# Key latents accumulated in five banks at once, the rotary key in two products, and six second-layer units loaded earlier

### What does this kernel compute?

```python
def mla_mixer(h, cos, sin, w_in, ...):            # h = rms_norm(x), 512 x 2048
    proj = h @ w_in                               # 2048 -> 512 + 512 + 64 + 2048
    c_q, c_kv, k_rope, gate = jnp.split(proj, [512, 1024, 1088], axis=-1)
    q  = (rms_norm(c_q, g_qa) @ w_q_up).reshape(B, S, 16, 192)
    kv = (rms_norm(c_kv, g_kva) @ w_kv_up).reshape(B, S, 16, 256)
    k_nope, v = jnp.split(kv, [128], axis=-1)
    k = concat([k_nope, broadcast(k_rope)])       # one rotary key of 64 for all heads
    ...                                           # norms, rotation, causal attention
    return (o * jax.nn.silu(gate)) @ w_o
# layer 0: x = x + mla_mixer(...)
# shared k, v = rms_norm(x) @ w_kv                ("kvw": 2048 x 1024)
# layer 1: x = x + swa_mixer(...)                 ("bin": 2048 x 4096, "wob": 2048 x 2048)
```

### What was edited?

The weights of the key latents come by rows of the contraction: 16 units of 128 x 576 (the 512 latent columns and the 64 rotary ones once) in place of ten of 128 x 1024. For each unit the four latent chunks get their three products and the rotary chunk two, all five accumulating in banks of their own over the 16 units. The rotary products take as stationary operand the high parts in 64 columns and the low parts beside them in 64 more, times the high part and times the low part of the input; the two halves of the result are then swapped by ScalarE and added by VectorE. The input of the key path comes in nine parts, the first two of one chunk of 128 rows each, by turns with the weights. The query-latent chunks use banks 6 and 7, and what follows from the key latents (parts, squares, sums, rotary key) is done during the query latents. The residual is loaded into x1 and added in place, with one wait for all four loads. In the space won, six units of layer 1 are loaded behind wo units 9, 10, 13, 16, 19 and 22, once the attention's outputs are done; the ring of 22 then begins with the seventh unit. The loads of the rows that the squares are taken from come later.

```diff
-XK_UNITS, XK_CH = 8, 2
+XK_PARTS = (0, 1, 2, 4, 6, 8, 10, 12, 14, KD)
+XK_UNITS = len(XK_PARTS) - 1
+CKV_W = LORA + ROPE
...
-XK_AFTER = {0: (0, 1, 2, 3), 1: (4, 5, 6, 7)}
+XK_AFTER = {0: 0, 1: 1, 2: 2, 4: 3, 5: 4, 6: 5, 8: 6, 10: 7, 12: 8}
 EARLY_AFTER = (12, 15, 18, 21, 24, 27)
-XQ_AFTER = {8: (0, 1), 9: (2, 3)}
+EXTRA_AFTER = (9, 10, 13, 16, 19, 22)
+EXTRA = len(EXTRA_AFTER)
+XQ_AFTER = {9: (0,), 10: (1,), 11: (2,), 13: (3,)}
...
-        add("ckv", 2 * KL + 2)
+        add("ckv", KD)
...
+        x1, extra_b, x1_tok, xb, x1_sq, acc_1, acc_own, kb_h, kb_l, kv_half, end = place(
...
 
         def latent_bank(j):
-            return bank[j % KL]
+            return bank[j]
+
+        rope_bank, sums_bank, tables_bank = bank[KL], bank[5], bank[2:6]
...
             def residual(m):
 
                 sp.wait_ge(s_used, used(unit("vup", 2 * GROUPS_A - 1)))
-                sp.dma_start(x_res[:, 4 * m:4 * m + 4, :], io["x_res"][:, 4 * m:4 * m + 4, :]).then_inc(s_res[m], 16)
-
-            def load_plain(u):
-
-                if u >= RING:
-                    sp.wait_ge(s_used_b, u - RING + 1)
-                elif u >= RING_B:
-                    sp.wait_ge(s_used, used(last_a(u - RING_B)))
-                elif u < 3:
-                    sp.wait_ge(s_of, (6, 11, 16)[u])
-                elif u == 3:
+                sp.dma_start(x1[:, 4 * m:4 * m + 4, :], io["x_res"][:, 4 * m:4 * m + 4, :]).then_inc(s_res, 16)
+
+            def load_extra(u):
+
+                sp.wait_ge(s_pv, A_HEADS)
+                name, i = plan.plain[u]
+                sp.dma_start(plain(u), io[name][i]).then_inc(s_extra, 16)
+
+            def load_plain(v):
+
+                if v >= RING:
+                    sp.wait_ge(s_used_b, EXTRA + v - RING + 1)
+                elif v >= RING_B:
+                    sp.wait_ge(s_used, used(last_a(v - RING_B)))
+                elif v < 3:
+                    sp.wait_ge(s_of, (6, 11, 16)[v])
+                elif v == 3:
                     sp.wait_ge(s_cql, KL)
-                elif u == 4:
+                elif v == 4:
                     sp.wait_ge(s_sc, 2 * A_HEADS)
-                elif u == 7:
+                elif v == 7:
                     sp.wait_ge(s_pv, A_HEADS)
-                name, i = plan.plain[u]
-                sp.dma_start(plain(u), io[name][i]).then_inc(ld_b[u % RING], 16)
+                name, i = plan.plain[EXTRA + v]
+                sp.dma_start(plain(EXTRA + v), io[name][i]).then_inc(ld_b[v % RING], 16)
...
-                sp.dma_start(raw(r, UW), io[name][i]).then_inc(ld[plan.slot[r]], 16)
-                for n in XK_AFTER.get(r, ()):
-                    sp.dma_start(xk_raw[:, XK_CH * n:XK_CH * n + XK_CH, :], io["xk"][n]).then_inc(ld_b[n], 16)
-                if (name, i) == ("ckv", 2):
+                width = CKV_W if name == "ckv" else UW
+                sp.dma_start(raw(r, width), io[name][i]).then_inc(ld[plan.slot[r]], 16)
+                if r in XK_AFTER:
+                    n = XK_AFTER[r]
+                    a, b = XK_PARTS[n:n + 2]
+                    sp.dma_start(xk_raw[:, a:b, :], io["xk"][a // 2][:, a % 2 * S:(a % 2 + b - a) * S]
+                                 ).then_inc(ld_b[n], 16)
...
+                if name == "wo" and i in EXTRA_AFTER:
+                    load_extra(EXTRA_AFTER.index(i))
...
             def latents_high(j):
 
-                out_ready(N_CKV + j)
+                act.wait_ge(s_used, used(unit("ckv", KD - 1)))
                 copy(c_hi[:, j, :], latent_bank(j)[:, :], gains[:, G_KVA + j:G_KVA + j + 1]).then_inc(s_ch, 1)
-                if j >= 2:
-                    act.wait_ge(s_sum, j - 1)
-                square(sq_c[:, j % 2, :], latent_bank(j)[:, :]).then_inc(s_sqc, 1)
+                square(sq_c[:, j, :], latent_bank(j)[:, :]).then_inc(s_sqc, 1)
+
+            def rotary_halves():
+
+                copy(kr_t1[0:ROPE, :], rope_bank[ROPE:P, :])
+                copy(kr_t1[ROPE:P, :], rope_bank[0:ROPE, :]).then_inc(s_krd, 1)
+
+            def rotary_squares():
+
+                act.wait_ge(s_krd, KRU)
+                square(kr_sq[0:ROPE, :], kr_t2[0:ROPE, :]).then_inc(s_krsq, 1)
...
+                if name == "ckv":
+                    rest(low(r)[:, 0:LORA], raw(r, LORA), high(r)[:, 0:LORA])
+                    rest(high(r)[:, CKV_W:CKV_W + ROPE], raw(r, CKV_W)[:, LORA:CKV_W],
+                         high(r)[:, LORA:CKV_W]).then_inc(s_lo, 1)
+                else:
+                    rest(low(r), raw(r, UW), high(r)).then_inc(s_lo, 1)
 
...
+            def rotary_joined():
+
+                dve.wait_ge(s_krd, KRX)
+                nc.vector.tensor_tensor(kr_t2[:, :], rope_bank[:, :], kr_t1[:, :], ALU.add).then_inc(s_krd, 1)
+                dve.wait_ge(s_krd, KRU)
+                nc.vector.tensor_scalar(krg[:, :], kr_t2[:, :], gains[:, G_KR:G_KR + 1], None,
+                                        ALU.mult).then_inc(s_krd, 1)
 
...
@@ -1440,11 +1482,11 @@
             for j in range(KD):
                 n = N_WO + j
                 splits(end_wo(j))
-                if j % 4 == 0:
-                    dve.wait_ge(s_res[j // 4], 16)
+                if j == 0:
+                    dve.wait_ge(s_res, 64)
 
                 dve.wait_ge(s_used, out_count(n))
-                link(nc.vector.tensor_tensor(x1[:, j, :], bank[n % 2][:, WIN:2 * WIN], x_res[:, j, :], ALU.add))
+                link(nc.vector.tensor_tensor(x1[:, j, :], bank[n % 2][:, WIN:2 * WIN], x1[:, j, :], ALU.add))
...
-            def latent_rows(j, first, last):
-
-                for k in range(first, last):
-                    r = unit("ckv", latent_unit(j, k // 8))
-                    if k % 8 == 0:
-                        latent_weights[j] = weights(r)
-                    w_hi, w_lo = latent_weights[j]
-                    cols = slice(k % 8 * P, (k % 8 + 1) * P)
-                    mm = three(latent_bank(j)[:, :], w_hi[:, cols], w_lo[:, cols], xk_hi[:, k, :],
-                               xk_lo[:, k, :], k == 0, k == KD - 1)
-                    if k % 8 == 7:
-                        mm.then_inc(s_used, 1)
-
-            latent_weights = {}
-            for n in range(XK_UNITS):
-                pe.wait_ge(s_xl, n + 1)
-                latent_rows(0, XK_CH * n, XK_CH * n + XK_CH)
-            latent_rows(1, 0, KD)
+            def latent_row(k):
+
+                r = unit("ckv", k)
+                w_hi, w_lo = weights(r)
+                for j in range(KL):
+                    cols = slice(j * P, (j + 1) * P)
+                    three(latent_bank(j)[:, :], w_hi[:, cols], w_lo[:, cols], xk_hi[:, k, :], xk_lo[:, k, :],
+                          k == 0, k == KD - 1)
+                both = w_hi[:, LORA:LORA + P]
+                nc.tensor.matmul(rope_bank[:, :], both, xk_hi[:, k, :], start=k == 0, stop=False)
+                nc.tensor.matmul(rope_bank[:, :], both, xk_lo[:, k, :], start=False,
+                                 stop=k == KD - 1).then_inc(s_used, 1)
+
+            for k in range(KD):
+                if k in XK_PARTS:
+                    pe.wait_ge(s_xl, input_count("xk", XK_PARTS.index(k)))
+                latent_row(k)
+
+            pe.wait_ge(s_xl, len(INPUTS))
             pe.wait_ge(s_cst, 16)
-            latent_sums(0)
-            latent_rows(2, 0, KD)
-            latent_sums(1)
-            latent_rows(3, 0, KD)
-            latent_sums(2)
-            pe.wait_ge(s_sqc, 1)
-            pe.wait_ge(s_pd, 1)
-            latent_rows(KL, 0, KD)
-            latent_sums(3)
-
-            pe.wait_ge(s_xl, XK_UNITS + XQ_UNITS)
             for j in range(KL):
                 window_chunk(N_CQ + j, rows_of("cq", j), inputs)
+                if j < 2:
+                    latent_sums(2 * j)
+                    latent_sums(2 * j + 1)
                 if j == 2:
                     pe.wait_ge(s_lat, 1)
+                    pe.wait_ge(s_cl, KL)
+                    pe.wait_ge(s_krd, KRU)
                     spread_tables()
...
-        "ckv": np.ascontiguousarray(standing(np.concatenate([w_in[:, LORA:2 * LORA], k_rope, k_rope], axis=1))[
-            [2 * j + half for u in range(2 * KL + 2) for j in range(KL + 1) for half in range(2)
-             if latent_unit(j, half) == u]]),
+        "ckv": np.ascontiguousarray(np.concatenate([w_in[:, LORA:2 * LORA], k_rope], axis=1).reshape(KD, P, CKV_W)),
         "qup": standing_pairs(np.concatenate(
```

More of the change, by code:

```diff
@@ L86 @@
 XQ_UNITS, XQ_CH = 4, 4
-XK_UNITS, XK_CH = 8, 2
+XK_PARTS = (0, 1, 2, 4, 6, 8, 10, 12, 14, KD)
+XK_UNITS = len(XK_PARTS) - 1
+CKV_W = LORA + ROPE
 SQ_RING = 2
 SQUARES = [("xw", i) for i in range(4)] + [("xs", i) for i in range(2 * TT)]
-SQUARES_AFTER = {7: 2, 9: 2, 11: 1, 13: 1, 16: 1, 18: 1, 25: 1, 26: 1, 29: 1, 31: 1}
-SQUARED_AT_LATENT = {1: 2, 2: 4, 3: 5}
+SQUARES_AFTER = {12: 2, 14: 2, 17: 1, 19: 1, 22: 1, 24: 1, 31: 1, 32: 1, 35: 1, 37: 1}
+SQUARED_AT_KEY = {13: 2, 15: 4}
+SQUARED_AT_CQ = {1: 5, 2: 6}
 SQUARED_AT_GATE = {0: 8, 2: 10, 4: 12}
```

(139 more changed lines are left out.)

40 lines of the change are left out of this document (15 added, 25 removed).

### Where does the old version spend its time?

The page is one execution under the profiler, slowest core; times in us unless marked ns, Lnnn a source line. Parts: engine busy times, 40 slices in busy tenths (PEclk is TensorE's granted clock), DMA queues, the critical chain, the costliest instruction groups (busy, mean ns, idle before and its releaser), DMA issues.

```text
span 628.0 us, 9103 instructions; the slowest of 8 cores (621.8 to 628.0 us)
## 1 busy us (share of the span) xinstructions
PE 600.4 (96%) x3452; PEld 464.4 (74%) x3452; DVE 335.6 (53%) x628; ACT 323.5 (52%) x633; POOL 164.0 (26%) x193
## 2 busy tenths in 40 slices
PE   2899999999999998999999998999999999999997
PEld 2688899999999876888888887999963333444532
DVE  4744466698789755645645745656620334732111
ACT  5656567887787736655646545657620213332100
POOL 0382000032112462740921912334330112100000
PEclk9999999999999999999999999999999999998888
DMA  8995498966777330203212134799899999999994
GB/s 242 331 314 169 137 297 234 306 206 201 212 213 206 122 115 2 68 0 102 68 38 97 34 79 127 217 299 306 267 323 337 338 310 313 351 338 314 343 329 132
DMA packets 36940, 132.48 MB, mean 211 GB/s; under 512 B 4128, under 2 KB 4384, under 8 KB 36896
## 3 DMA queue, kind: packets, MB, share of 16 engines
q1 hardware_dynamic: 36896, 131.89, 67.2%
HBM read 131.35 MB, written 0.52 MB: 210 GB/s over the span
## 4 chain that ended last, share of the span: by engine, by line
PE 85%; DVE 6%; ACT 4%; DMA 2%; issue 1%; SPq 1%; DVEq 0%; ACTq 0%
PE bank L1685 21%; PE bank L2047 13%; PE bank L1689 10%; PE bank L1706 8%; PE bank L1708 7%; PE bank L1707 7%; PE bank L2032 4%; DMA xk_raw<-in_xk 2%; PE bank L2036 2%; PE bank L1948 2%; PE bank L1907 1%; DVE kr_l L1118 1%; DVE k_lo L1118 1%; PE bank L1910 1%; ACT k_hi L709 1%
## 5 line engine op out<-in xcount | busy, mean ns | idle before, releaser
L1118 DVE TENSOR_TENSOR low_a<-raw_a,high_a 128x1024 fp32r<-128x1024 f32 x104 | 133.2, 1298 | 60.8 <-ACT high_a L709 59.9
L709 ACT ACTIVATE high_a<-raw_a 128x1024 fp32r<-128x1024 f32 x110 | 114.1, 1056 | 38.0 <-DMA raw_a<-in_wo 22.2
L1685 PE MATMUL bank<-xq,high_a 128*128 128x384 f32 x320 | 93.7, 361 | 0.0
L1689 PE MATMUL bank<-xq,low_a 128*128 128x192 f32 x320 | 77.5, 252 | 0.0
L1685 PE MATMUL bank<-qn,high_a 128*128 128x384 f32 x256 | 74.5, 361 | 0.2
L1689 PE MATMUL bank<-qn,low_a 128*128 128x192 f32 x256 | 62.1, 252 | 1.0 <-DVE qn L1118 1.0
L1689 PEld LDWEIGHTS bank<-xq,low_a 128*128 128x128 f32 x320 | 60.9, 191 | 0.0
L1685 PEld LDWEIGHTS bank<-xq,high_a 128*128 128x128 f32 x320 | 59.7, 188 | 0.2 <-issue 0.2
L604 POOL TENSOR_TENSOR q_sql<-q_sq,q_sqh 128x192 fp32r<-128x192 f32 x24 | 18.8, 784 | 127.8 <-ACT q_sqh L714 127.8
L1706 PE MATMUL bank<-high_a,c_hi 128*128 128x512 f32 x128 | 50.8, 397 | 1.1 <-DVE kr_l L1118 1.0
L1708 PE MATMUL bank<-high_a,c_lo 128*128 128x512 f32 x128 | 50.0, 391 | 0.0
(11 more groups left out here) (276 smaller groups left out, 1199.3 us busy)
## 6 DMA issues: line engine op xcount, KB each, us to landing
raw_c<-in_bin SPq DMA_DIRECT2D x34, 512.0 KB, 9.5
raw_a<-in_gate SPq DMA_DIRECT2D x32, 512.0 KB, 4.5
raw_a<-in_wo SPq DMA_DIRECT2D x32, 512.0 KB, 6.4
raw_b<-in_bin SPq DMA_DIRECT2D x30, 512.0 KB, 9.4
raw_c<-in_wob SPq DMA_DIRECT2D x20, 512.0 KB, 18.2
raw_a<-in_qup SPq DMA_DIRECT2D x12, 512.0 KB, 4.6
raw_b<-in_wob SPq DMA_DIRECT2D x12, 512.0 KB, 18.8
raw_a<-in_ckv SPq DMA_DIRECT2D x10, 512.0 KB, 12.0
```

The lines of the kernel that those rows point to most:

```text
L709: return nc.scalar.activation(dst, src, ACT.Copy)
L1118: return nc.vector.tensor_tensor(dst, src, high.bitcast(F32), ALU.subtract)
L1685: return nc.tensor.matmul(dst[:, 0:2 * WIN].rearrange("p (a w) -> p a w", a=2), w_hi[:, cols], both, start=first, stop=last)
L1689: return nc.tensor.matmul(dst[:, 0:WIN], w_lo[:, cols], highs, start=False, stop=False)
```

### How long did it take before?

| what | value |
| --- | --- |
| time, median of 3 runs | 630.44 us (629.93 to 631.02) |
| profiled execution: its time, span of the slowest core (core 0) | 629.86 us, 628.0 us |
| span and mean granted TensorE clock of core 0 | 628.0 us, 0.982 |
| of core 1 | 626.9 us, 0.982 |
| of core 4 | 621.8 us, 1.000 |
| of core 5 | 626.5 us, 1.000 |
| core 0 busy: TensorE, VectorE, ScalarE, GpSimd | 600.4, 335.6, 323.5, 164.0 us |
| moved from memory | 131.35 MB, 210 GB/s over the span |

### What happened to the run time?

The kernel now needs 1.8% more time.

The changed kernel took 641.3 us (median of 4 runs, 639.3 to 644.0) against 630.4 us before (median of 3 runs, 629.9 to 631.0): 1.0175 times the time before, 95% interval 1.0121 to 1.0229. All medians here leave out executions in a slower state of the chip, in which the cores of a die show a lower clock (one of four before, at 651.9 us). The forecast was 623.2 us, 618.0 to 627.5; the kernel became slower by about 11 us.

What follows compares the result with a forecast made beforehand. TensorE was taken to bound the kernel where the change acts. From 630.4 us, 7.7 us saved in the key latents and 0.7 us added gave a stated 623.2 us, 618.0 to 627.5 in 8 of 10 cases.

Steps and rivals of the forecast that it cites:

- The rotary chunk in two products: Key latents, TensorE: the rotary chunk falls from 48 products to 32, at 0.227 us each, saving 3.6 us.
- the early wait: Key latents: TensorE's one wait, 1.57 us, goes, since a row of the contraction now holds about 3.2 us of work.
- the earlier start: Start of the key latents: TensorE begins near 9 us instead of 11.65 us, with less to load first; 2.5 us sooner.
- What is added: Behind the query latents: swap and sum of rotary halves and the latents' parts, on ScalarE and VectorE, cost up to 0.7 us.
- The six units relieve the last stage: Last stage: early loading takes 9.5 us of transfer from a saturated stretch; core 5 gains 2.7 us, core 0 nothing.
- The extra transfers: Output projection, DMA share already 0.88 then 0.96: a wo unit landing late because of the six units may cost 0 to 3 us.
- The strongest way to the other side: Ahead of the wo weights: extra loads starve TensorE by 9.5 us, nothing returns at the end, 632.9 us; slower given 0.06.
- Core 0 sets the time: Last stage: core 0, at mean granted clock 0.87, is paced by TensorE, gains nothing there and sets the time, about 623.2 us.

### Why was the prediction wrong?

The kernel took 641.3 us for 630.4; 623.2 us had been forecast. The main cause is a standstill of the one load queue. ScalarE squares rows of the input for the norms. The change moved its fifth and sixth square from ahead of the first query-latent chunk to the second and third. The loads of the seventh and eighth set of rows reuse their buffers, and SyncE issues them in between the weights, so it stood still until those squares were done (pauses of 14.8 and 7.3 us; 40.2 us of waiting for squares in all between 30 and 110 us, 10.9 us before), with the last query-latent weights and the gate weights behind it. TensorE ran dry for up to 6.8 us and then got half its clock until 108 us. With the squares' rows loaded by ScalarE instead, the changed kernel fell from 1.0175 to 0.9965 times the time before, 13.2 us; with nothing but those two squares late, the old kernel rose to 1.0205 times, 12.9 us. The second largest cause is the six layer-2 units loaded early, which cost 4.0 us (layer 2 is the reference's layer 1).

Point by point:

- **The rotary chunk in two products saves 3.6 us, the early wait 1.6 us, the earlier start 2.5 us.** Right in mechanism, the start 0.8 us too small. TensorE began at 7.8 us for 11.1 (3.3 us), it did not wait in the key latents, and its work on them fell from 56.7 us (without the wait and the sums) to 53.2 us, 3.5 us. They were done 12.2 us sooner: these three, and 3.8 us of sums that only moved into the next stage. With the key latents' change but without the early units, and with the squares' rows loaded by ScalarE, the kernel took 621.8 us for 627.8, 6.2 us less by the ratio; the forecast for that part was 7.0 us.
- **What is added falls on ScalarE and VectorE behind the query latents and costs up to 0.7 us.** This step failed, and with it the forecast. It counted the work of the two engines and not their order: it did not ask which loads wait for ScalarE's squares, nor what stands behind those loads in the queue, though the diff moved both the squares and their loads. The stage took 18.9 us more. 13.9 us of it went when only the squares' loads left the queue (152.0 to 138.1 us). The remaining 5.0 us are about 4.0 us of sums moved here, which are no loss as the key latents are shorter by them, and waits and clock. So even without the standstill the step was too small: on the slowest core of the kernel with the key latents' change alone, waits came to 1.9 us and the clock to 1.7 us.
- **The six units relieve the last stage, so that the cores at full clock gain 2.7 us.** Wrong. Layer 2 took 156.1 us for 156.3, or for 155.8 on the six cores that were at full clock before, and TensorE waited 3.8 us for the last weights on the slowest core, no less than the 2.7 us seen on core 5 before. The early buffers are used first and never refilled; the refill of the ring's first slot waits until seven units are used, and the queue paused for 13.3 us at 478 us (1.7 us in the kernel without the six). The transfers taken out of the stretch were given back as that pause: the engines were busy 0.71 of the time from 480 to 500 us. That the pause gives all of it back is read from the trace; keeping the early buffers for the last units instead, which would avoid it, was not tried, since their space is needed for other data by then.
- **The extra transfers cost the output projection 0 to 3 us.** The mechanism was right, the size too small, and the sum for the time put it at nothing without a reason. (The sum, 630.4 - 7.7 + 0.7, gives 623.4 us, not the 623.2 us stated.) The stage took 86.2 us for 81.2; without the six units it took 81.6 us in the same kernel, and 81.4 for 85.7 us in the kernel with the squares' loads taken off the queue, where they cost 4.0 us of the whole. The DMA share was 1.00 from 420 to 460 us; TensorE waited 2.9 us for the low parts of wo units, and the clock was 0.96 and 0.95 in the two windows of 20 us.
- **The strongest way to the other side: the extra loads starve TensorE by their whole 9.5 us, 632.9 us.** It named the right kind of cause, a load held up in the one queue, at the wrong place: half of its size came true there, and the greater part of the loss arose 340 us earlier.
- **Core 0 sets the time, by its low clock at the end.** Not borne out: in the profiled execution after, core 3 was the slowest with a clock of 1.00 in layer 2 until 630 us, core 0 had 1.00 there as well, and the three cores that lost least in the stage behind the key latents (146 to 148 us in it, the others 151 to 156 us) ended first. A lower clock on two cores comes and goes from run to run: of 13 runs of the old kernel on the other chip, one had two cores at 0.98, and none of the others had a core below 0.99. The forecast took it from a single profile for a trait of the kernel.

### What carries over to other kernels?

Where one queue issues loads for several consumers, each load that waits for a buffer holds up all loads behind it (here two such waits cost 13 us): when a diff moves the work that frees such a buffer, find the queue position of the load that reuses it and compare the two times before counting any gain. The sign in a trace is a stretch in which the DMA engines stand idle just before the compute engine does. Here buffers that were filled early, used first and not refilled only shifted transfers into a pause later (13.3 us). That they would shorten the end if the ring behind them could go on being filled is likely, but was not tried.

### What was not expected of the hardware?

The granted clock made the longest wait of TensorE in the changed kernel, 6.8 us, about twice as dear. Behind it the clock was 0.50 (1.2 GHz) and stayed there for the 12 us from 96 to 108 us, though TensorE was busy 3.8 and then all 4.0 us of each 4 us from 100 us on. By the windows, 6.3 us of work were lost to it until 112 us. On core 6 of the old kernel with the two squares late it was 0.86, 0.78 and 0.64 over three windows of 12 us. The Trainium skill, "TensorE: Matmul & The Clock Gate", part 1, describes a gate that passes half of the clock's pulses to an array that has been idle, 1.2 for 2.4 GHz; the trace agrees with its 0.50. Even a wait of 1.05 us, followed by 2 us of products of one column, stood ahead of a window of 8 us at 0.79 (in the kernel with the key latents' change alone). Neither of the two alone did this where the traces have it alone: a wait of 1.57 us in the old kernel, at 20 us, with products of 512 columns behind it, stood in windows at 1.00, and so did 1.84 us of such one-column products without a wait ahead of them, at 76 us in the changed kernel.
